# A mixture-of-experts stage: the first gather placed before the pass count is read, later first quarters gathered one batch ahead, and three weight loads moved

**Profile.** One profiled execution on the slowest core, in us unless ns is written; L12 is line 12 of the kernel. 1 busy time (PEld: TensorE's weight loads), 2 busy tenths in 40 slices (PEclk: granted clock), 3 DMA queues, 4 the chain that ended last, 5 costly groups with the idle time before them and its releaser, 6 DMA issues.

```text
span 660.4 us, 9826 instructions
## 1 busy us (share of the span) xinstructions
PE 601.7 (91%) x4074; PEld 452.4 (69%) x4074; DVE 267.6 (41%) x434; ACT 224.9 (34%) x340; POOL 99.2 (15%) x81
## 2 busy tenths in 40 slices
PE   6999999899999999999999999799999977777895
PEld 5887789688888999988888988434443332232374
DVE  4259862733524544477652573511111111100273
ACT  2522324123302533446466643411211201100474
POOL 1000051231205100024546900000000000000000
PEclk9999999999999999999999999899999998878898
DMA  8533110100033857516152999999999999999901
GB/s 312 220 122 134 65 64 2 28 37 1 1 128 109 304 174 284 187 65 255 65 193 78 415 380 372 420 388 424 420 421 423 421 422 422 423 422 421 399 3 65
DMA packets 23077, 156.57 MB, mean 237 GB/s; under 512 B 2689, under 2 KB 2817, under 8 KB 4609
## 3 DMA queue, kind: packets, MB, share of 16 engines
q1 hardware_dynamic: 23040, 156.06, 59.8%
HBM read 155.00 MB, written 1.05 MB: 236 GB/s over the span
## 4 chain that ended last, share of the span: by engine, by line
PE 59%; SPq 16%; DVE 10%; DMA 6%; POOL 3%; issue 3%; ACT 2%; DVEq 0%; PEldq 0%; ACTq 0%
SPq L402 10%; PE ps L511 7%; SPq L410 5%; PE ps L773 5%; PE ps L807 5%; PE ps L764 4%; DMA mem_high<-wd 4%; PE ps L578 4%; PE ps L493 4%; PE ps L1022 3%; PE ps L952 3%; PE ps L893 3%; PE ps L644 3%; PE ps L660 2%; DMA mem_low<-stream 2%
## 5 line engine op out<-in xcount | busy, mean ns | idle before, releaser
L1035 ACT ACTIVATE mem_low<-ps 128x512 f32<-128x512 f32 (+1 forms) x94 | 52.4, 587 | 151.9 <-PE ps L644 39.0
L1365 POOL TENSOR_TENSOR part<-mem_low,part 128x512 fp32r<-128x512 f32 x40 | 56.0, 1400 | 135.5 <-ACT part L1035 133.2
L952 PE MATMUL ps<-mem_low,mem_high 128*32 128x512 f32 x512 | 63.8, 625 | 10.3 <-DMA mem_low<-wgu 10.3
L807 PE MATMUL ps<-part 128*128 128x256 f32 x384 | 50.7, 287 | 0.8 <-ACT mem_high L1035 0.8
L1035 ACT ACTIVATE mem_high<-ps 128x512 f32<-128x512 f32 (+2 forms) x41 | 21.1, 514 | 79.5 <-PE ps L977 35.6
L807 PEld LDWEIGHTS ps<-part 128*128 128x128 f32 x384 | 47.3, 192 | 1.1 <-issue 1.0
L578 PE MATMUL ps<-mem_high,mem_low 128*128 128x256 f32 x192 | 45.8, 383 | 1.7 <-DVE mem_low L1484 1.7
L1035 ACT ACTIVATE part<-mem_low 128x2048 fp32r<-128x2048 f32 x22 | 41.9, 1906 | 13.3 <-DMA mem_low<-stream 8.9
L943 PEld LDWEIGHTS ps<-mem_high 128*128 128x128 f32 x256 | 32.1, 197 | 19.8 <-issue 19.8
L1358 POOL TENSOR_TENSOR mem_low<-mem_low,mem_high 128x512 f32<-128x512 f32 x20 | 23.8, 1204 | 124.3 <-ACT mem_low L1035 109.6
L511 PE MATMUL ps<-mem_high,mem_low 128*128 128x256 f32 x192 | 42.3, 378 | 0.0
(11 more groups left out here) (256 smaller groups left out, 908.5 us busy)
## 6 DMA issues: line engine op xcount, KB each, us to landing
mem_low<-wgu SPq DMA_DIRECT2D x64, 1024.0 KB, 24.3
mem_low<-stream SPq DMA_DIRECT2D x41, 1024.0 KB, 5.0
mem_high<-wd SPq DMA_DIRECT2D x16, 1024.0 KB, 25.9
mem_low<-wd SPq DMA_DIRECT2D x16, 1024.0 KB, 22.6
mem_low<-wpg SPq DMA_DIRECT2D x4, 1024.0 KB, 25.9
mem_high<-crw SPq DMA_DIRECT2D x1, 1280.0 KB, 15.1
mem_low<-xT SPq DMA_DIRECT2D x4, 256.0 KB, 4.2
mem_low<-xtok SPq DMA_DIRECT2D x1, 1024.0 KB, 5.3
```

Source lines behind the costliest of these rows:

```text
L807: m = mm(ps[:, 6, c * T:(c + 1) * T], w_parts[part_slot(n)][wp][:, k, c * P:(c + 1) * P], hT_parts[hp][:, k], start=k + p == 0, stop=k == ...
L952: m = mm(ps[e * SLOTS:(e + 1) * SLOTS, 6], hg[:, k, e * SLOTS:(e + 1) * SLOTS], gu_w[q][j][e // 2][:, e % 2, k % 2], start=k == 0, stop=k ...
L1035: return A(o, i, ACT.Copy, scale=scale)
L1365: ins = Pg.tensor_tensor(low[:, cs], whole[:, cs], high[:, cs].bitcast(F32), ALU.subtract)
```

**Old kernel.**

| What | Before |
|---|---|
| Time, median of 3 runs | 663.75 us (662.79 to 664.41) |
| Profiled execution: its time, its span | 662.18 us, 660.4 us |
| PE busy in the span | 601.7 us (91%) |
| DVE, ACT, POOL busy | 267.6, 224.9, 99.2 us |
| Moved by DMA | 156.57 MB, mean 237 GB/s |
| Mean DMA share of queue 1 | 59.8% of 16 engines' span |

**Reference program.**

```python
def hierarchical_moe(h, w_router_group, w_router_expert, w_exp_gate, w_exp_up, w_exp_down):
    ...
    grp_probs = jax.nn.softmax((ht @ w_router_group).astype(jnp.float32), axis=-1)
    grp_w, grp_idx = lax.top_k(grp_probs, 1)
    exp_logits = jnp.einsum('td,gde->tge', ht, w_router_expert).astype(jnp.float32)
    sel = jnp.take_along_axis(exp_logits, grp_idx[:, :, None], axis=1)[:, 0]
    top_v, top_i = lax.top_k(sel, TOP_K_EXPERT)
    top_w = jax.nn.softmax(top_v, axis=-1) * grp_w
    ...
    for g in range(N_EXPERT_GROUPS):
        hg = jnp.einsum('td,edf->tef', ht, w_exp_gate[g])
        hu = jnp.einsum('td,edf->tef', ht, w_exp_up[g])
        act = jax.nn.silu(hg) * hu * combine[:, g, :, None]
        y = y + jnp.einsum('tef,efd->td', act, w_exp_down[g])
    return y.reshape(b, s, dm)
```

**Change tried.** In PE's program the transposes of the second half of the tokens are interleaved with the first logits. The positions and the count are computed in separate PSUM banks with a signal each, and DVE computes the positions and the first selection before the count. The first gather is issued before the count is read; within the loop a batch gathers the next batch's first piece after its own last quarter. The low parts of `y` are written over `y`'s own memory and the high parts over memory of the queries; this frees a gate/up buffer of the second set, so that its quarter 1 and part 1 of the second down weights are loaded earlier in the stream of units, and the transposed activations move into the ring's memory, which makes quarter 2 wait for the logits. The diff, with its context cut:

```diff
...
...
 RING = 3
-SMALL = 320
+SMALL = 326
 XPARTS = 4
...
...
             mixed_parts = [part(f"mixed_part{i}") for i in range(2)]
-            y_parts = [part(f"y_part{i}") for i in range(2)]
+            early.enter_context(nc.sbuf_tensor("skipped_y", [P, 2 * UNIT], F32))
             h3_parts = [part(f"h3_part{i}") for i in range(2)]
...
             last_parts = [part(f"last_part{i}") for i in range(4)]
+        y_at = HIGH + N_CST + N_CVEC + SMALL + KD * T
+        yq_at = y_at + 2 * NPAIR * T + N_CRW - N_CST
+        with ExitStack() as early:
+            early.enter_context(nc.sbuf_tensor("skipped_low", [P, y_at], F32))
+            y_low_part = early.enter_context(nc.sbuf_tensor("y_low_part", [P, UNIT], F32R))
+            early.enter_context(nc.sbuf_tensor("skipped_high", [P, yq_at - y_at - UNIT], F32))
+            y_high_part = early.enter_context(nc.sbuf_tensor("y_high_part", [P, UNIT], F32R))
+        with ExitStack() as early:
+            early.enter_context(nc.sbuf_tensor("skipped_wpg", [P, GU1 + 2 * UNIT], F32))
+            wpg_more = [early.enter_context(nc.sbuf_tensor(f"wpg_part{i}", [P, UNIT], F32R)) for i in range(2)]
         mem_low = ctx.enter_context(nc.sbuf_tensor("mem_low", [P, HIGH], F32))
...
...
         mT_parts = [m.rearrange("p (k t) -> p k t", k=KD) for m in mixed_parts]
-        yT_parts = [y.rearrange("p (b k t) -> p b k t", b=2, k=NPAIR) for y in y_parts]
+        yT_parts = [y.rearrange("p (b k t) -> p b k t", b=2, k=NPAIR) for y in (y_high_part, y_low_part)]
 
...
...
         gates = [gates_a] + gates_b + [take(2, 2 * T)]
-        take = region(GU1, ring_at)
-        take(2 * UNIT)
+        take = region(ring_at, DN)
         x1T = take(KD, T)
+        take = region(high_pre + KD * T + 4 * UNIT, COLS)
         wr = take(KD, 36)
...
...
             return [x.rearrange("p (k f) -> p k f", k=KD // WPG_PIECES)
-                    for x in (mixed_parts, y_parts, late_parts[0:2], late_parts[2:4])[j]]
+                    for x in (mixed_parts, wpg_more, late_parts[0:2], late_parts[2:4])[j]]
 
...
...
             for n in range(GATE_UNIT, MERGE_UNIT + RING):
+                if n == GATE_UNIT + 3:
+                    load_down(0, 0, 1, True, (1,))
+                if n == GATE_UNIT + 4:
+                    load_gate_up(0, 0, 1, True, (1,))
                 if n == GATE_UNIT + 6:
...
...
             sp.wait_ge(S("unit_used"), MERGE_UNIT + 1)
-            load_down(0, 0, 1, True, (1,))
             load_gate_up(0, 0, 0, True, (1,))
...
...
             unit(40, 40 % RING)
+            sp.wait_ge(S("merged"), 3)
             sp.dma_start(wr, router).then_inc(S("ld_wr"), 16)
...
...
             sp.wait_ge(S("unit_used"), UNITS)
+            load_gate_up(0, 0, 1, True, (0,))
+            sp.wait_ge(S("logits_out"), 1)
+            load_gate_up(0, 0, 1, True, (2,))
             load_down(0, 0, 1, True, (0,))
-            load_gate_up(0, 0, 1, True, (0,))
-            sp.wait_ge(S("x1_ready"), 3)
-            load_gate_up(0, 0, 1, True, (2,))
-            sp.wait_ge(S("logits_out"), 1)
-            load_gate_up(0, 0, 1, True, (1,))
             sp.wait_ge(S("x1_moved"), 1)
...
...
             pe.wait_ge(S("x1T_ready"), 2)
+            turn_x1(1, 0)
+            for hf in range(2):
+                for k in range(4 * hf, 4 * hf + 4):
+                    m = mm(ps[:, 4, 0:36], x1T[:, k, 0:P], wr[:, k], start=k == 0, stop=k == KD - 1)
+                if hf == 0:
+                    turn_x1(1, 1)
             for k in range(KD):
-                m = mm(ps[:, 4, 0:36], x1T[:, k, 0:P], wr[:, k], start=k == 0, stop=k == KD - 1)
-            turn_x1(1, 0)
-            turn_x1(1, 1)
-            pe.wait_ge(S("x1T_ready"), 3)
-            pe.wait_ge(S("x1T_kept"), 1)
-            for k in range(KD):
+                if k == 0:
+                    pe.wait_ge(S("x1T_ready"), 3)
+                if k == 4:
+                    pe.wait_ge(S("x1T_kept"), 1)
                 m = mm(ps[:, 5, 0:36], x1T[:, k, P:2 * P], wr[:, k], start=k == 0, stop=k == KD - 1)
...
...
             mm(ps[:, 6, E:2 * E], C("ones"), chosen[:, 0], start=True, stop=False)
-            mm(ps[:, 6, E:2 * E], C("before"), chosen[:, 1], start=False, stop=True)
-            mm(ps[:, 6, 2 * E:3 * E], C("ones"), chosen[:, 0], start=True, stop=False)
-            mm(ps[:, 6, 2 * E:3 * E], C("ones"), chosen[:, 1], start=False, stop=True).then_inc(S("pos_out"), 1)
-
-
-            pe.wait_ge(S("passes_ready"), 1)
-            passes = pe.value_load(npass_i[0:1, 0:1], min_val=1, max_val=NPASS)
+            mm(ps[:, 6, E:2 * E], C("before"), chosen[:, 1], start=False, stop=True).then_inc(S("pos_out"), 1)
+            mm(ps[:, 7, 0:E], C("ones"), chosen[:, 0], start=True, stop=False)
+            mm(ps[:, 7, 0:E], C("ones"), chosen[:, 1], start=False, stop=True).then_inc(S("pos_out"), 1)
+
+
+            def gather(q, j):
+                for k in range(2 * j, 2 * j + 2):
+                    for t in range(NT):
+                        m = mm(ps[:, 4 + j % 2, (k % 2 + 2 * (j // 2)) * P:(k % 2 + 2 * (j // 2) + 1) * P],
+                               h2[:, t, k * P:(k + 1) * P], sel[:, q, t], start=t == 0, stop=t == NT - 1)
+                m.then_inc(S("gath_out"), 1)
+
+            pe.wait_ge(S("h2_ready"), NT)
+            pe.wait_ge(S("sel_ready"), 1)
+            gather(0, 0)
             pe.sem_inc(S("gu_quarter"), 8)
...
                 pe.sem_inc(S(name), 1)
-            pe.wait_ge(S("h2_ready"), NT)
+            pe.wait_ge(S("passes_ready"), 1)
+            passes = pe.value_load(npass_i[0:1, 0:1], min_val=1, max_val=NPASS)
             with pe.Fori(0, passes) as b:
...
                         done = 2 * trip + q
-                        pe.wait_ge(S("sel_ready"), done + 1)
-
-                        def gather(j):
-                            if j < 2:
-                                pe.wait_ge(S(f"ysb{j}_ready"), done + 1)
-                            else:
-                                pe.wait_ge(S(f"gath{j - 2}_ready"), 2 * done + 1)
-                            for k in range(2 * j, 2 * j + 2):
-                                for t in range(NT):
-                                    m = mm(ps[:, 4 + j % 2, (k % 2 + 2 * (j // 2)) * P:(k % 2 + 2 * (j // 2) + 1) * P],
-                                           h2[:, t, k * P:(k + 1) * P], sel[:, q, t], start=t == 0, stop=t == NT - 1)
-                            m.then_inc(S("gath_out"), 1)
 
...
...
 
-                        gather(0)
-                        gather(1)
                         gate_up(0)
-                        gather(2)
+                        pe.wait_ge(S("ysb1_ready"), done + 1)
+                        gather(q, 1)
+                        pe.wait_ge(S("ysb0_ready"), done + 1)
+                        gather(q, 2)
                         gate_up(1)
-                        gather(3)
+                        gather(q, 3)
                         gate_up(2)
                         gate_up(3)
+                        pe.wait_ge(S("sel_ready"), done + 2)
+                        gather(1 - q, 0)
                         pe.wait_ge(S("selw_ready"), done + 1)
...
...
                         pe.wait_ge(S("actT_ready"), done + 1)
+                        pe.wait_ge(S("gath0_ready"), 2 * done + 3)
                         for f in range(F // P):
...
...
             A(stat_a[:, 6:8], stat[:, 20:22], ACT.Exp).then_inc(S("route_exp"), 1)
-            a.wait_ge(S("passes_ready"), 1)
+
             def keep_gathered(j):
...
 
+            a.wait_ge(S("gath_out"), 1)
+            keep_gathered(0)
+            a.wait_ge(S("passes_ready"), 1)
             passes = a.value_load(npass_i[0:1, 0:1], min_val=1, max_val=NPASS)
...
                         done = 2 * (b * (NBATCH // 2) + i) + q
-                        for j in (0, 2):
-                            a.wait_ge(S("gath_out"), 4 * done + j + 1)
-                            keep_gathered(j)
+                        a.wait_ge(S("gath_out"), 4 * done + 3)
+                        keep_gathered(2)
                         a.wait_ge(S("gu_quarter"), 4 * done + 12)
                         A(silu, ps[:, 6, 0:F], ACT.Silu).then_inc(S("silu_ready"), 1)
+                        a.wait_ge(S("gath_out"), 4 * done + 5)
+                        keep_gathered(0)
                         a.wait_ge(S("actT_out"), done + 1)
...
...
 
+            def select(half, slots, columns):
+                tt(sel[:, half].rearrange("p t (e s) -> p t e s", s=SLOTS),
+                   slots.unsqueeze(1).unsqueeze(1).broadcast_to([P, NT, BATCH, SLOTS]),
+                   columns.unsqueeze(3).broadcast_to([P, NT, BATCH, SLOTS]), ALU.is_equal).then_inc(S("sel_ready"), 1)
+
             m1, m2, gw, w1, w2, top = [stat[:, c:c + NT] for c in (26, 28, 30, 32, 34, 22)]
...
...
             do(tt(ex, rmask, comb, ALU.add), "mask_ready")
+            do(ts(posm[:, :, 0:E], ex, -4096.0, 4096.0, ALU.mult, ALU.add))
```

(14 more changed lines are left out.)

**Estimate beforehand.** From the router on, weight loads at 422 GB/s bound the kernel, its end following the later of first release and drained preloads. An earlier release (gather 2.6, transposes about 1, positions 0.4; stated 4.2 us) gave 663.75 - 4.2 = 659.5 us, range 656.6 to 662.0.

**After the run.** The edit hardly moved the run time (-0.45%).

| What | Before | After |
|---|---|---|
| Time, median of 6 runs | 663.91 us (662.23 to 665.04) | 660.38 us (658.13 to 661.48) |
| Ratio to before, 95% interval | | 0.9955 (0.9939 to 0.9970) |
| Profiled execution: time, span | 662.18, 660.4 us | 661.48, 659.7 us |
| PE busy in the span | 601.7 us | 599.8 us |
| Issue of the first load behind a release | 431.54 | 431.08 |

The change makes the kernel faster by 0.45%, 3.0 us (2.0 to 4.0), by the ratio; the two medians lie 3.5 us apart. The profiled execution of after is the slowest of its six, so its span hides most of the gain. It has to be read stretch by stretch.

What follows compares the result with a forecast made beforehand.

Steps and rivals of the forecast that it cites:

- The main cause: Weight stage: its end moves with the later of first release, 431.54 to near 427.3, and drained preloads; 4.2 us in all.
- The tail: After the weight stage: it follows the stage's end near 611; no gain was booked for it.
- the loop's other reordering: Expert loop, beyond the first gather: lies under the DMA bound; no gain was booked for it.
- Preloads: Loads before the release: 3 MB moved to 275 to 300, 7.5 us less, part turning idle; drained near 426.
- The gather ahead of the count: Before the first quarter: one gather runs under the count's load; quarter starts near 426.7 instead of 429.3, 2.6 us saved.
- fewer position matmuls: Positions ahead of the count, in the router: fewer matmuls save 0.4 us.
- Transposes among the logits: Router's start: transposes ahead of the first logits let DVE's copy, at 413.09, start about a microsecond earlier.
- The sum: Whole kernel: 663.75 - 4.2 = 659.5 us, with the release near 427.3.
- The step that failed: First gate/up quarter: can start near 426.7 instead of 429.3, 2.6 us saved; no change of its duration was booked.
- The strongest way to end slower: Attention stage, paced by PE and POOL: 3 MB ahead of gate units delay it 7.5 us, 667.0 us; slower 0.05.

Runs made afterwards that it cites:

- the second trace after: The changed kernel run again unchanged, timed against the kernel before: 659.78 us, ratio 0.9956 (0.9943 to 0.9970).

**Why the prediction was mostly right, and where its size came from.**

The prediction was 659.5 us (656.6 to 662.0), 4.2 us faster. Measured were 660.38 us and 3.0 us (2.0 to 4.0). Direction and range held; the size was too large. Below, a quarter is the first quarter of the gate/up weights that PE multiplies, the release is the issue of the first load that may overwrite it, the preloads are the expert weights loaded ahead of it, and the residual sum is the DVE operation with which the router's chain begins.

**The main cause, shown.** The weight stage is DMA-bound at 422 GB/s from the moment at which PE releases the first gate/up quarter, so its end follows that release, and the new order of work brings the release nearer to the start of the router: from the residual sum it took 25.32 us before, 23.14 and 22.08 in the two traces after. With the new order alone, and the layout and loads of the kernel before, the kernel took 659.84 us, ratio 0.9966, most of the change's 0.9955 or 0.9956.

That the end follows is seen in the start of the last down matmuls, 182.53 us behind the release before, 182.63 and 182.66 in the two traces after, and 182.54 and 182.59 with the loads and layout alone and with 24 bytes of offset alone, although these releases lie between 430.39 and 434.51. In the other three traces the distance is longer: 183.46 with the new order alone, where DMA was still full of preloads, 183.06 with matmuls added in three of PE's waits, and 184.24 with matmuls added in the farthest of these waits only, where DMA moved just 364 GB/s between 435 and 440. The last of these is not explained.

**The tail, which the forecast put at nothing.** The stage gives only a part of the gain. In the second trace after, the last down matmuls start 1.02 us earlier than before, but the execution ends 2.4 us earlier (span 658.0 against 660.4). These matmuls took 1.93 us at full clock, and 3.56 before at half. They took 3.56 to 3.62 us in all three traces with the old order, and 1.92 or 1.93 in four of the five with the new one (3.25 in the first trace after). PE's wait just ahead of them was 2.32 to 2.98 us long in the four traces with the half clock and 1.15 to 1.47 in the others. The forecast said that the loop's other reordering lies under the DMA bound, but that reordering puts the next gather's first piece into this very place, between the last quarter and the down matmuls. So the order probably shortens that wait and saves the clock, though not in the first trace after (2.78 us). No run takes this gather out alone, and it is not shown.

**Preloads: bytes moved are not time won. Right.** I took the end to move with the later of release and drained preloads, and 7.5 us of moved bytes to turn partly into idle time. After the change DMA moves nothing from 430 to 432 us, and with the loads and layout alone it idled at a share of 0.13 from 430 to 434 and the kernel was not faster but slower (1.0016). The preloads drained near 428.4, an estimate from the share of 0.41 in the microsecond from 428. Less the 1.72 us by which that trace enters the router late, it is 426.7, where I had 426. Without the moved loads the new order finds DMA still full at its release, and the last down matmuls start 183.46 us behind it instead of about 182.6: some 0.9 us is what the moved loads are worth, and only together with the earlier release. It is read from single traces; the times of the two kernels (0.9966 against 0.9956) do not tell them apart.

**The gather ahead of the count. Right in direction; one figure by luck.** I expected the quarter 2.0 us behind the count, with the gather done, in place of 5.3. It starts 1.98 us behind it in the first trace after, but that is not the reading of the count and the entry of the loop that the forecast meant. In the three traces in which the gather ran at full clock, ACT's copy of it was done at least 0.30 us ahead of the quarter, and the quarter started 1.50 to 1.55 us behind the count. In the first trace after, the gather ran at half clock, the copy ended at 427.33, and the quarter started at 427.38. I had the count 0.7 us later for the selection ahead of it and 0.4 us earlier for fewer position matmuls, 0.3 in all. Against the expert choice it came 0.39 us later in the four traces with the position matmuls at full clock, and 0.97 in the first trace after, where two of them took 0.61 us instead of 0.39.

**Transposes among the logits. Right, a little low.** From the residual sum to the first use of the logits it took 415.98 - 406.22 = 9.76 us before and 416.44 - 407.94 = 8.50 after: 1.26 us, about a microsecond forecast.

**The sum.** The terms that the forecast names, 2.6 us for the gather, about one for the transposes and 0.4 for the position matmuls, make 4.0 us and not 4.2; 0.2 us of it have no source.

**The step that failed: the quarter's duration.** I let the quarter start earlier and kept its 2.1 us. After the change it took 3.64 and 3.29 us, 3.64 with the order alone and 3.35 with matmuls added in the farthest wait. Before, a stretch at a granted clock of 0.5 lay over the two gathers, whose 3.33 us for 16 matmuls became 2.05 at full clock in later traces, and the quarter ran almost wholly at 2.4 GHz. My sum struck out gathers priced at half clock and booked the quarter at full clock. The wait for the count did not leave with the gather; what followed it was now the quarter. With matmuls added in PE's waits for the expert choice, the selection and the count, the clock stayed at 1.00, the quarter took 1.92 us, and the release came 20.40 us behind the residual sum, 4.92 nearer than before. So at full clock the order is worth more than the 4.2 us of the forecast, and the half clock took it back. Of the 2.74 us between the first trace after and that kernel, 1.72 lie in the quarter, 0.58 in the count and 0.43 in the quarter's start.

On the cause of the fall the traces show this: with only the first of the three waits filled, PE was busy for 1.25 and 1.02 us of two 2 us stretches around the quarter's start, and the clock fell; with all three filled it was busy for 1.78 and 1.85, and the clock stayed. That is one trace of each. The Trainium skill, "TensorE: Matmul & The Clock Gate", section "What's actually happening", says that the gate sets PE's clock by how busy PE has recently been; its section "HAM oscillation — how this bites in real kernels" tells of work that starts cold after each wait. This case's traces agree with both.

**What was missing: the layout's 24 bytes.** The padding constant SMALL grew from 320 to 326 and moved everything behind it. That alone slows GpSimd's masking from 1204 to 1379 ns (after: 1379 too). In the two traces with matmuls added in PE's waits, which have these bytes too, the work comes 0.5 to 0.6 us further behind between 120 and 278 us. In the four other traces with these bytes, a stretch at half clock fell between 130 and 185 us as well, and the loss was 1.4 to 2.5 us; the two traces without them have neither. In the two traces after, the router began 1.72 and 2.09 us late, and so the release came only 0.46 and 1.15 us earlier, although it stood 2.18 and 3.24 us nearer to the residual sum. With the 24 bytes alone the kernel took 663.94 us against 663.03 (1.0012, 0.9998 to 1.0026). A cost of 0.5 us at least belongs in the sum. That the bytes also bring the early half clock fits four of six against none of two, but is not shown.

**The strongest way to end slower did not happen.** I feared that the 3 MB put ahead of the attention stage's units would delay it by up to 7.5 us. They delay nothing: the changed kernel issues a load of that stage 1.83 us later than the kernel before at 264.70 (262.87 before), ahead of the first moved load at 270.83, and its lag is still 1.83 us at 278 us (279.66 against 277.83) and 1.81 us where the merge products start (382.67 against 380.86).

**What to carry to other kernels.**

Where a stage is bound by loads that wait for buffers, price a change by the time of the first release and check that the preloads have drained by then; bytes moved earlier are only worth the part for which DMA was still busy at that moment. When a duration is taken from a row, read the granted clock over it: work shifted behind a wait can inherit the half clock of what used to stand there (the quarter took 3.3 to 3.6 us here instead of 2.2), and a sum that mixes rows of both clocks wins microseconds that don't exist. A diff that changes a padding constant has changed the addresses of everything behind it; look at durations of engines that the change doesn't touch.

**What was not expected of the hardware.**

An offset of 24 bytes in one operand of a GpSimd tensor_tensor of 128x512 float32 changes its mean from 1204 to 1379 ns (two traces against six). GpSimd's subtraction of the same shape takes 1400 ns in both the kernel before and after where it reads a tile that did not move, and goes from 1176 to 1356 ns in the four instances that read moved memory. The Trainium skill, "GPSIMD Engine Reference", section "2.1 Instruction dispatch", says that the two inputs of such an instruction take turns at one read port of SBUF. Whether that has to do with the offset, no run here shows.
